# Eighty rows in place of seventy-nine for two small input loads, and a new memory layout of one input

## The diff under test

`PH` goes from 15 to 16: `x_rows` and `pool_mat` have 80 rows, and so do the tiles `xr` and `pool_m` that the matmuls read. The added first row of `pool_mat` is zero. `x_window` is laid out in memory so that each of the four loads reads one contiguous block of 512 KB; before, the 4 KB of a partition lay 16 KB apart from those of the next. The number, size and order of the loads are otherwise the same.

```diff
-PH = max(WINDOWS) - 1
+PH = max(WINDOWS)

-    x_window = dram("x_window", [P, KT, SEQ])
+    x_window = dram("x_window", [KT // 2, P, 2, SEQ])

-                        sp.dma_start(x_raw[:, tiles_in, :], x_window[:, tiles_in, :]).then_inc(x_in[part], 16)
+                        sp.dma_start(x_raw[:, tiles_in, :], x_window[part]).then_inc(x_in[part], 16)

-            "x_window": turned(end - SEQ),
+            "x_window": np.ascontiguousarray(turned(end - SEQ).reshape(P, KT // 2, 2, SEQ).transpose(1, 0, 2, 3)),
```

## The program it belongs to

```python
def multiscale_pool(u, pool_w, pool_scale):      # windows 2, 4, 8, 16; one group of 256 channels each
    cs = jnp.cumsum(u, axis=1)
    for g, win in enumerate(POOL_WINDOWS):
        c = cs[..., sl]
        lag = jnp.pad(c, ((0, 0), (win, 0), (0, 0)))[:, :s]
        outs.append((c - lag) / jnp.minimum(count, float(win)) - uf[..., sl])
    ...

z = x @ w_in + b_in                              # columns: pool, lru, b, c, h, three gates
merged = gate0 * y_pool + gate1 * y_lru + gate2 * y_conv
x = layer_norm(ALPHA * x + merged @ w_mix_out)
x = layer_norm(ALPHA * x + cross_attention(x, mem))
x = layer_norm(ALPHA * x + (silu(x @ w_gate) * (x @ w_up)) @ w_down)
```

## Baseline

| | |
|---|---|
| time, median of 3 runs | 347.55 us (346.72 to 358.96) |
| profiled execution, span of the slowest core | 357.5 us |
| spans of the cores 0 to 3 / 4 to 7 in it | 352.6 to 353.7 / 357.1 to 357.5 us |
| TensorE matmul busy | 309.3 us (87%) |
| VectorE / ScalarE busy | 134.1 us (38%) / 127.3 us (36%) |
| memory traffic of one core | 104.07 MB, mean 291 GB/s |
| chain that ended last, largest shares | PE 67%, DVE 8%, ACT 7%, SPq 7% |
| SyncE's queue, waiting for TensorE's L401 to free a slot | 160.3 us in 56 waits |

### Profiler output for the unedited kernel

How to read it: one execution, slowest core, us unless ns; L and a number is a source line. 1 busy time by engine, 2 the same in 40 slices (tenths; PEclk the granted TensorE clock), 3 DMA queues, 4 the chain that set the end, 5 groups by cost and what they waited for, 6 DMA issues and landing times.

```text
span 357.5 us, 3943 instructions; the slowest of 8 cores (352.6 to 357.5 us)
## 1 busy us (share of the span) xinstructions
PE 309.3 (87%) x1321; PEld 152.8 (43%) x1321; DVE 134.1 (38%) x220; ACT 127.3 (36%) x174; POOL 4.0 (1%) x9
## 2 busy tenths in 40 slices
PE   0644989889999999997999599969997999999990
PEld 0323646354556563533333224747632333344330
DVE  0610578778687764865620302211003000000003
ACT  2401438696969837457601302131004020000001
POOL 1100000000000000000000000000000000000000
PEclk9985699999999999999888678877886788888896
DMA  6519999999959999999999999999799899999801
GB/s 140 207 36 249 326 321 358 334 346 344 336 215 301 347 326 306 323 342 339 341 340 342 347 344 340 331 302 358 223 308 337 260 299 335 352 341 340 276 3 30
DMA packets 16404, 104.07 MB, mean 291 GB/s; under 512 B 1876, under 2 KB 2339, under 8 KB 5632
## 3 DMA queue, kind: packets, MB, share of 16 engines
q1 hardware_dynamic: 15584, 101.73, 85.6%
q0 software_dynamic: 352, 1.62, 1.6%
q10 hardware_dynamic: 448, 0.47, 0.7%
HBM read 103.55 MB, written 0.26 MB: 290 GB/s over the span
## 4 chain that ended last, share of the span: by engine, by line
PE 67%; DVE 8%; ACT 7%; SPq 7%; issue 6%; DMA 4%; DVEq 1%; ACTq 0%
PE ps L401 35%; PE ps L504 8%; PE ps L432 5%; PE ps L415 4%; DMA ring<-weights 4%; SPq L360 3%; PE ps L677 3%; PE ps L648 2%; PE ps L663 2%; SPq L369 2%; PE ps L519 2%; PE ps L455 2%; PE ps L442 1%; ACT L872 1%; SPq L367 1%
## 5 line engine op out<-in xcount | busy, mean ns | idle before, releaser
L401 PE MATMUL ps<-ring,x_t 128*64 128x512 f32 (+1 forms) x152 | 42.0, 721 | 0.6 <-DVE x_t L1159 0.6
L401 PE MATMUL ps<-ring,xo 128*64 128x512 f32 x120 | 28.6, 602 | 0.0
L401 PEld LDWEIGHTS ps<-ring,x_t 128*64 128x64 f32 x152 | 14.0, 168 | 26.5 <-issue 26.5
L1203 DVE TENSOR_TENSOR hid<-ps,silu 128x512 f32<-128x512 f32 (+1 forms) x3 | 1.9, 647 | 47.7 <-PE ps L401 47.7
L1012 DVE SCALAR_TENSOR_TENSOR v<-zl,par,v 128x512 f32<-128x512 f32 x24 | 18.0, 750 | 4.2 <-ACT v L780 2.6
L401 PE MATMUL ps<-ring,hid_t 128*64 128x512 f32 x72 | 18.2, 664 | 0.0
L504 PE MATMUL ps<-x_h,w_h 128*128 128x512 f32 x64 | 17.8, 413 | 0.2 <-DVE x_l L956 0.2
L1133 DVE BATCH_NORM_STATS2 stats<-ps 128x6 f32<-128x512 f32 x3 | 2.1, 699 | 41.9 <-PE ps L725 23.5
L504 PE MATMUL ps<-x_l,w_h 128*128 128x512 f32 x64 | 17.1, 403 | 0.0
L504 PE MATMUL ps<-x_h,w_l 128*128 128x512 f32 x64 | 17.1, 403 | 0.0
L519 PE MATMUL ps<-v,rate 128*128 128x512 f32 x32 | 15.7, 614 | 0.6 <-DVE v L1016 0.6
(11 more groups left out here) (196 smaller groups left out, 457.8 us busy)
## 6 DMA issues: line engine op xcount, KB each, us to landing
ring<-weights SPq DMA_DIRECT2D x70, 1024.0 KB, 14.0
late_ring<-weights SPq DMA_DIRECT2D x9, 1024.0 KB, 19.0
ring<-weights SPq DMA_DIRECT2D x10, 512.0 KB, 16.9
mid_ring<-weights SPq DMA_DIRECT2D x4, 1024.0 KB, 16.6
ring<-weights SPq DMA_DIRECT2D x4, 768.0 KB, 7.7
late_ring<-weights SPq DMA_DIRECT2D x3, 768.0 KB, 8.9
x_raw<-x_window SPq DMA_DIRECT2D x4, 512.0 KB, 11.4
mem<-mem_rows POOLq DMA_DIRECT2D x1, 1024.0 KB, 11.7
```

Of the source, the lines that this page charges most:

```text
L401: ins = nc.tensor.matmul(ps[half * T:(half + 1) * T, bank, 0:w], stationary(2 * u + k2), src[:, at:at + w], start=start and k2 == 0, stop= ...
```

## On the chip

The edit saved 4.1% of the run time.

The kernel with the change takes 334.99 us (median of 5 runs, 331.41 to 346.56) against 347.55 us before (5 runs, 346.03 to 358.96). In some executions, and on the chips of the experiments in nearly all, part of the cores run at a lower granted clock and take longer; so the ratio is taken from the undisturbed executions, and the table of the experiments also has medians of cores 0 to 3. The ratio is 0.9593, with a 95% interval of 0.9526 to 0.9659: a gain of about 4%, or 14 us (11.9 to 16.5).

What follows compares the result with a forecast made beforehand. The prediction took the start to be bound by one slow transfer, the 79-row pair. Gains of 10.1 + 3.3 + 1.5 = 14.9 us, less about 3, gave net 12: 347.5 to 335.5 us, range 331 to 341.5.

Steps and rivals of the forecast that it cites:

- One engine of sixteen: From 14 to 26 us the 79-row pair uses about one DMA engine, at 34 GB/s; its 395 KB take about 11.6 us.
- TensorE's wait of 10.06 us for the pooling matrix: At the start, TensorE's wait for pool_m goes, counted as 10.1 us of gain.
- The clock: At full clock the pooling matmuls take 3.3 us, not 6.6, and the next 3 us of matmuls about 1.5 less.
- 14.9 in all: Gross gain at the start, in us: 10.1 for the wait, 3.3 and 1.5 for the clock.
- The rest is carried to the end: Later TensorE has almost no idle time for a load, so an earlier start should be carried to the end.
- The rival: Weight stream, not TensorE, paces the whole run; a third of the gain kept, about 343 us; within 2% had 0.13.
- This other rival: Granted clock sinks later because TensorE pauses less early on; no clear gain; within 2% had 0.13.
- The x layout: Contiguous layout of the x loads priced at nothing: each partition's piece is 4 KB before and after.
- The size: Whole kernel: net 12 us, 347.5 to 335.5 us; faster by over 2% had 0.86.
- The take-back: About 3 us off the gross gain for a smaller lead of the weights, whose stream starts only 10.5 us earlier.

## Afterwards

### Why the prediction was right, and where it was off

The main cause of the gain: a load of 79 rows goes through one of the sixteen DMA engines, at 27 GB/s, and it stood in front of the first large weights; TensorE therefore reached those weights (the wide weights of line 432, used right behind the pooling) 14 us later, and it paces nearly all of the rest of the run. With the row count alone changed to 80, the kernel took 342.14 us where the one before took 356.58 on the same chip, the same ratio (0.9595) as for the whole change (0.9593, 0.9526 to 0.9659).

- **One engine of sixteen.** The prediction read this from a DMA share of 0.08 and 34 GB/s between 14 and 26 us. It holds: in the middle of the transfer the share is 0.06 and the rate 27 GB/s, and with 82 rows 0.13 and 53 GB/s. With 80 rows each of the two loads leaves fifteen more packets under 512 B than with 79, with 82 rows one more, as if every engine in use added one. The Trainium skill, in "DMA: Bandwidth & Descriptors", section "Why a DMA increments its semaphore by 16 and not by 1", says that a transfer is put on the largest number of engines up to 16 that divides the sizes of the slowest dimension of both sides. By that rule 79 gives 1, 80 gives 16 and 82 gives 2, and the runs agree in all three: 82 rows took 349.02 us, about half way. How long the two loads take, 11.6 us at 34 GB/s in the prediction, came out short: the mean of 34 GB/s contains the end of the transfers before it, and at 27 GB/s 404,480 bytes take 15 us.
- **TensorE's wait of 10.06 us for the pooling matrix goes.** It went: the 16 matmuls of the pooling start at 21.71 us, right behind the work before them.
- **The clock.** TensorE came out of the wait at half clock; the prediction took 3.3 us from the pooling matmuls and 1.5 us from the next ones for that. They take 3.62 us where they took 7.17, at a clock of 1.00 and not 0.50, half against full speed, and the first wide matmul starts 13.2 us earlier (the sum to that point was 10.06 + 3.3 = 13.4). The matmuls behind the first twelve on wide weights start 14.6 us earlier (42.55 to 27.95 us), so 1.4 us more; 14.9 in all were forecast.
- **About 3 us are given back for a smaller lead of the weights.** The direction is right, the size was too large. Up to the end of the recurrent branch TensorE's lead shrinks from 13.8 to 12.8 us between the kernel before and the one with the change, and from 13.9 to 11.2 us between 79 and 80 rows on another chip. The waits for weights that VectorE has yet to split grow from 1.9 to 3.9 and from 2.2 to 4.9 us (medians of cores 0 to 3). With 80 rows and the pooling matmuls made five times over, so that TensorE was as late as before and the stream early, the same stretch took 120.1 us; with 80 rows alone it took 121.4 on the same chip, in the run with a later spare copy, and 124.2 on another. So 1 to 3 us hang on the weights' lead.
- **The rest is carried to the end because TensorE paces the run.** With the pooling matmuls made five times over, the early stream brought almost nothing: 357.61 against 359.57 us, ratio 0.9923 (0.9845 to 1.0). The rival, that the weight stream paces the whole run and only a third is kept, is refuted by it. A part of the rival is true at the end: in the profile after the change TensorE waits 7.1 us in seven waits for weights, 6.7 of them behind 300 us.
- **The granted clock might sink later, as TensorE pauses less early on.** This other rival didn't come true either. On one chip in one session the median granted clock of cores 0 to 3 was 0.912 before and 0.933 with 80 rows. In the profiled executions core 0 had, from 200 to 250 and from 250 to 300 us, 0.88 and 0.85 with 79 rows, and 0.87 and 0.86 with 80.
- **The x layout is priced at nothing.** Alone it took 356.37 us against 356.58.
- **The size.** Net 12 us were forecast, 335.5 us; measured were 334.99 us in the median and about 14 us by the ratio (0.0407 of 347.55), and its interval, 11.9 to 16.5 us, still holds the 12. The take-back is the term that fits least: of the 14.6 us at the start nearly all arrive at the end, and at the end of the recurrent branch 1.0 us was gone and not 3. Whether the 2 us more come from it the runs don't settle: the profiled executions with 79 and 80 rows end 9.8 us apart on cores 0 to 3 (340.4 and 330.6), while the medians over all their runs are 13.7 us apart (342.5 and 328.8). Single executions scatter by more than the term in question.

What the prediction had not seen is which of the two waits matters. It let TensorE's wait for the pooling matrix `pool_m` stand for the loss and the stalled stream beside it. With `pool_m` early and a 79-row load behind it, TensorE waited 15.16 us for the next weights instead, and the time was 352.86 us, with 342.14 for the 80 rows alone. Taking only `pool_m` out of the slow load would have helped little. The profile before shows it too, in ScalarE's timeline (core 7), where the first wide weights are copied for the split:

```profile
34.01 1.06 ACT L734 ACTIVATE wide<-ring 128x1024 fp32r<-128x1024 f32 x1 [17.39 <-DMA ring<-weights]
```

ScalarE waits 17.39 us for them, until 34.01 us, and TensorE starts on them at 38.18. With the change this copy starts at 21.59 us.

### What to carry to other kernels

Look for stretches in which the DMA share is a small multiple of a sixteenth, and at the row count of what is then in flight: one padded row can be worth 14 us. A small load with such a row count costs not only those who read it but all that is issued behind it and needed soon, even where the total rate looks full. When a start is shortened, find out what paces the rest before the gain is counted: here holding TensorE back by 14 us cost what the change had brought, though the stream stayed early.

### What the runs showed of the hardware

- A stream at full rate can still starve its reader. With one 79-row load ahead, 311 and 313 GB/s moved between 26 and 34 us, and the first wide unit, issued from 5.67 us on, let TensorE go on only at 38.74 us.
- The low clock also followed a short pause: TensorE had run matmuls from 13.9 to 22.3 us, and after a wait of 2.93 us those of 82 rows took 6.09 us at a granted clock of 0.54, where 80 rows without a wait took 3.62 us at 1.00.
- A load of 79 rows holds up the issuing engine as well: SyncE's next issues lasted 8.33 and 11.12 us, against 0.70 and 0.64 us with 80 rows. With 82 rows the second of them lasted 7.59 us.
- The count of packets under 512 B goes with the number of engines that a load uses: a spare load of 79 rows into on-chip memory added one, going from 79 to 80 rows fifteen per load, from 79 to 82 rows one per load.
- A copy of 79 rows between two contiguous blocks of device memory left no packets of 4 KB but 16 of 8 KB or more and 16 under 512 B, and landed in 9.1 us, among the weights; its row count didn't set its packets.
